# One core, a hybrid decoder layer: stage ends, the gate heads and the trunk in another order, and the compress weights loaded later

## The chip, the core and the metric

The kernel runs on one core of a Trainium2 chip. The metric is device time in microseconds for one launch; lower is better. A run before the change takes 2998.27 us (median of 3, 2996.59 to 3003.57).

## What is computed

One decoder layer over 1024 prompt tokens and 8 x 8 sample tokens (T = 1088 columns), model width 1024. Three branches read the same normalised input: a gated linear recurrence (HGRN2, 4 heads of 128), a state space model (S5) and sparse attention (NSA: compressed, selected and window keys). They are merged through three sigmoid gates, projected, and followed by a SwiGLU block. The lines that the change touches compute this:

```python
xn = rms_norm(x, w["norm_mix"])
(hq, hf, hi, hg, su, nq, kc, ..., ga, gb, gc) = jnp.split(xn @ w["w_in"], IN_OFFSETS, axis=-1)
...
o_hg, s_hg = hgrn2_scan(silu(hq), log_f, k_in, hi, s0)
o_a = rms_norm(o_hg, w["hg_out_norm"]) * silu(hg)
...
m = sigmoid(ga) * (o_a @ wb[0]) + sigmoid(gb) * (o_b @ wb[1]) + sigmoid(gc) * (o_c @ wb[2])
x = x + m @ w["w_out"]
gate, up = jnp.split(rms_norm(x, w["norm_ffn"]) @ w["w_gate_up"], [D_FF], axis=-1)
x = x + (silu(gate) * up) @ w["w_down"]
```

## The kernel before, in words

The kernel is a row of stages, each with its own instruction list per engine and its own semaphores: projection (to about 500 us), HGRN with the gate projection (508 to 961), compression of the cached keys (to about 1294), sample attention (to 1497), prompt attention (to 1878), trunk (to the end). A stage ends when all engines have met: POOL clears the stage's semaphores and releases the others (`stage_semaphores`, lines 82 to 98). Every engine works its list in order, and so does each queue that issues transfers: SP, ACT and POOL.

Every large product is three: a weight tile and an input are each split into a rounded part ("hi", made by ACT) and the rest ("lo", made by DVE or POOL), and TensorE does lo x hi, hi x lo and hi x hi. So a weight tile's way is: transfer, ACT hi, DVE lo, TensorE. Weights have two slots, and the products two sets of PSUM banks.

**Projection (`project_stage`).** The last feature rows (`stage`) are stored by POOL after the last products (lines 285 to 292). SP loads the first gate weight tile (`gates.w[:, 0]`, line 246) ahead for the next stage.

**HGRN (`hgrn_stage`).** A loop over 4 heads. The gate projection (24 tiles of weights) fills TensorE between the recurrence's small steps: each head has 6 tiles of 3 column pieces, 18 pieces of 24 products, put between the recurrence's levels. Five pieces open a head; the last one stands at its end, behind the head's outputs (L2373 to L2379, small products), the squares of them (ACT L2308) and the sum of the squares (TensorE L2385). A piece lies in one of three banks until ACT copies it out (L2286), so three pieces at most can be ahead of ACT. ACT's list for a head opens with the sigmoids of the head's raw rows and ends with the store of the head's output, which waits for DVE's normalisation. SP's list for a head is: raw rows (L2227), v rows, states, then the gate weights of 5 tiles and of the next head's first. `ahead_weights.load` (L819, 2 MB: the compress stage's first weights) stands between the third and the fourth head.

**Prompt attention (`prompt_attention_stage`).** POOL stores each head's rows (L1919) and waits for all stores before the stage ends. SP has loaded the trunk's first inputs ahead.

**Trunk (`trunk_stage`).** Parts one after the other on TensorE: transposes and the S5 output gate, MERGE (8 units of three branch products, 4 k-tiles each), OUT (8 units of 8 k-tiles), UP and DOWN twice. A unit of 8 k-tiles is 72 products. Each part's first unit waits for inputs that the part before it makes: `br_lo` (L2851) for branch 1, `in_lo` (L2896) for OUT, `in_lo` (L2926) scaled by the norm's gain for UP. UP also needs the sum of squares over all rows (L2722), its root and its reciprocal (L2935). POOL stores the last rows (L2641).

Of the kernel before, what the change touches and what calls it, by code (L numbers as in the profile page):

```python
# [11 lines left out]
P = 128  # L12
# [56 lines left out]
class GateWeights:  # L69


    def __init__(self, nc, ctx):
# [28 lines left out]
def project_stage(nc, gates, first_gate, x_t, g_mix, x, x_lo, x_hi, w_feat, w_tok, feat_out, tok_out, a_re, a_im, log_dt, b_in, c_in, d_in, h0_in, ident_in, s5_rows, h_prompt, h_sample):  # L101
# [9 lines left out]
    with ExitStack() as ctx:  # L111
# [78 lines left out]
        def _(sp):  # L190
# [55 lines left out]
            sp.dma_start(gates.w[:, 0], first_gate).then_inc(gate_in, 16)  # L246
# [11 lines left out]
            sp.wait_ge(S["h_stored"], 32)  # L258

        @block.gpsimd  # L260
        def _(pool):
# [23 lines left out]
            with pool.Fori(0, NF // 2) as i:  # L285
# [157 lines left out]
        def _(act):  # L443
# [91 lines left out]
            act.wait_ge(gate_in, 16)  # L535
# [1262 lines left out]
class GluInputs:  # L1798
# [5 lines left out]
    def __init__(self, nc, new_sem):  # L1804
# [8 lines left out]
        self.loaded = new_sem("glu_loaded")  # L1813

# [6 lines left out]
def prompt_attention_stage(nc, ahead, ahead_in, heads_t, qkv, tok, copies, copies_w, kt_cmp, v_cmp, ident_in, out_rows):  # L1821
# [7 lines left out]
    with ExitStack() as ctx:  # L1829
# [52 lines left out]
        def _(sp):  # L1882
# [25 lines left out]
            ahead.load(sp, *ahead_in)  # L1908

        @block.gpsimd  # L1910
        def _(pool):
# [5 lines left out]
            for h in range(NH):  # L1917
                pool.wait_ge(S["tile_set"], NT * (h + 1))
                pool.dma_start(out_rows[:, h * HD:(h + 1) * HD].rearrange("(n p) d -> p n d", p=P), out[:, h % 2]).then_inc(out_stored[h % 2], 16)  # L1919
            for x in range(2):  # L1920
                pool.wait_ge(out_stored[x], 16 * (NH // 2))
# [218 lines left out]
def hgrn_stage(nc, gates, ahead_weights, ahead_in, feat, tok, x_lo, x_hi, w_gates, lb_logits, out_gain, state_in, masks_in, ident_in, own_in, out_t, state_p, state_s):  # L2140
# [14 lines left out]
    with ExitStack() as ctx:  # L2155
# [33 lines left out]
        gw_in, g_out = [new_sem("hg_gw_in0"), new_sem("hg_gw_in1")], [new_sem("hg_g_out0"), new_sem("hg_g_out1")]  # L2189
# [21 lines left out]
        def _(sp):  # L2211
# [10 lines left out]

            def head(h, more):
# [51 lines left out]
        def _(act):  # L2275
# [12 lines left out]
            with act.Fori(0, NHG) as h:  # L2288
                act.wait_ge(S["raw_in"], (h + 1) * 48)
                act.wait_ge(S["sig_used"], h * 4 + 1)  # L2290
                act.activation(sig[:, 0], raw[:, 1], ACT.Sigmoid).then_inc(S["sig_done1"], 1)
                act.activation(sig[:, 1], raw[:, 1], ACT.Sigmoid, scale=-1.0).then_inc(S["sig_done1"], 1)
                act.wait_ge(S["sig_used"], h * 4 + 2)
# [3 lines left out]
                copy_gates(h, 0, AT_START + LEVELS)  # L2297
# [7 lines left out]
                copy_gates(h, AT_START + LEVELS, 3 * CHUNKS - 1)  # L2305
# [10 lines left out]
                act.dma_start(out_t[bass.ds(h * P, P), :], o[:]).then_inc(S["stored"], 16)  # L2316

        @block.tensor
        def _(pe):
# [12 lines left out]
            with pe.Fori(0, NHG) as h:  # L2332
# [48 lines left out]

                pe.wait_ge(S["sq_done"], h * 3 + 3)
# [4 lines left out]
                gate_pieces(h, 3 * CHUNKS - 1, 3 * CHUNKS)  # L2387
# [118 lines left out]
def trunk_stage(nc, glu, x_t, feat, a_t, c_rows, c_t, w_branch, w_out, w_gu, w_down, g_ffn, x1_t, y_t):  # L2506
# [5 lines left out]
    with ExitStack() as ctx:  # L2512
# [16 lines left out]
        in_lo, in_hi = act_in_r[:, 0], act_in_r[:, 1]  # L2529
# [21 lines left out]

        const_in, rows_in, c_in, br_in = sem("const_in"), sem("rows_in"), sem("c_in"), sem("a_in")
# [7 lines left out]
        in_hi_set, in_split = sem("in_hi_set"), sem("in_split")  # L2560
# [3 lines left out]
        r_in, added, y_out = [sem("r_in0"), sem("r_in1")], sem("added"), [sem("y_out0"), sem("y_out1")]  # L2564

# [4 lines left out]
        def _(sp):  # L2570
# [8 lines left out]

            sp.dma_start(rows, c_rows.rearrange("(n p) c -> p n c", p=P)).then_inc(rows_in, 16)  # L2580
# [25 lines left out]
            for h in range(2):  # L2606
# [14 lines left out]
                with sp.Fori(0, pairs - 1) as i:  # L2621
                    for s in range(2):
# [3 lines left out]
                        sp.dma_start(resid[:, s], x1_t[bass.ds(i * 256 + (s + 2) * P, P), :]).then_inc(r_in[s], 16)  # L2626

        @block.gpsimd
        def _(pool):
# [7 lines left out]
            for h, dst in ((0, x1_t), (1, y_t)):  # L2637
                with pool.Fori(0, KD // 2) as i:
# [3 lines left out]
            for s in range(2):  # L2642
                pool.wait_ge(y_out[s], 16 * KD)
# [512 lines left out]
```

## Time and profile before

| what | value |
|---|---|
| runs | 2996.59, 2998.27, 3003.57 us |
| the profiled execution | 2997.86 us, its span 2996.4 us, mean granted TensorE clock 0.952 |
| TensorE (PE) busy | 2792.1 us, 93% of the span |
| DVE, ACT, POOL busy | 1292.3, 838.2, 413.3 us |
| transfers | 307.03 MB, mean 102 GB/s |

How to read it: an engine's busy time is the time in which it had an instruction running; products are pipelined, so a busy TensorE can still run at half of its clock. The clock has two levels, 1.2 and 2.4 GHz, shown as granted shares 0.5 and 1. The view of waits names, for each line of an engine, what ended the idle time before it. A time from the span's start is written as a plain number of us.

### The profile page before, as it was taken

How to read it: one execution, taken by the hardware profiler on the slowest of the kernel's cores; microseconds unless marked ns; L12 is line 12 of the kernel's file. 1: busy time of each engine (PE TensorE's matmuls, PEld its weight loads, DVE VectorE, ACT ScalarE, POOL GpSimd, SP SyncE). 2: the span in 40 equal slices, each digit the busy share in tenths (PEclk: the TensorE clock that was granted, in tenths of full speed). 3: DMA queues.
4: the chain of work that ended last, by engine and by line, in shares of the span. 5: the costliest groups of instructions: out<-in, count | busy, mean ns of one | idle time of the engine just before them, and what ended most of it. 6: DMA issues, size and time to landing. Idle time of an engine off the chain costs nothing. (4 is left out here: it accounts for less than half of the span.)

```text
span 2996.4 us, 46646 instructions
## 1 busy us (share of the span) xinstructions
PE 2792.1 (93%) x17082; PEld 2562.1 (86%) x17082; DVE 1292.3 (43%) x3010; ACT 838.2 (28%) x1559; POOL 413.3 (14%) x560
## 2 busy tenths in 40 slices
PE   6999998999997899978859999899999999999998
PEld 5888998989987677745648888699989999999998
DVE  7555411443443586434446665445353331233321
ACT  4221111111111344434436655322132220111110
POOL 2111000221221433157500000000000000000000
PEclk8999999999998799989969988999999999999999
DMA  3222123133131677767431111333211113211122
GB/s 131 87 83 69 63 94 116 61 107 110 60 136 60 194 244 238 226 175 223 127 90 50 51 47 53 129 132 139 94 51 42 42 62 116 75 42 42 50 101 88
DMA packets 194061, 307.03 MB, mean 102 GB/s; under 512 B 41151, under 2 KB 146814, under 8 KB 191670
## 3 DMA queue, kind: packets, MB, share of 16 engines
q1 hardware_dynamic: 155106, 221.13, 23.2%
q0 software_dynamic: 20400, 63.59, 6.0%
q10 hardware_dynamic: 18404, 20.41, 2.1%
q8 instruction: 81, 1.33, 0.2%
q14 instruction: 70, 0.57, 0.1%
HBM read 239.78 MB, written 79.29 MB: 106 GB/s over the span
## 5 line engine op out<-in xcount | busy, mean ns | idle before, releaser
L2655 PE MATMUL tr_ps<-tr_act_in_r,tr_w_hi 128*128 128x364 f32 (+1 forms) x2496 | 488.0, 331 | 0.0
L2655 PEld LDWEIGHTS tr_ps<-tr_act_in_r,tr_w_hi 128*128 128x128 f32 x2496 | 429.5, 190 | 0.0
L2655 PE MATMUL tr_ps<-tr_wide_r,tr_w_hi 128*128 128x364 f32 (+1 forms) x1632 | 316.7, 329 | 0.0
L2655 PE MATMUL tr_ps<-tr_act_in_r,tr_w_r 128*128 128x364 f32 (+1 forms) x1248 | 278.8, 332 | 14.0 <-DVE tr_act_in_r L2896 6.9
L2655 PEld LDWEIGHTS tr_ps<-tr_wide_r,tr_w_hi 128*128 128x128 f32 x1632 | 278.2, 188 | 0.0
L2655 PEld LDWEIGHTS tr_ps<-tr_act_in_r,tr_w_r 128*128 128x128 f32 x1248 | 219.9, 190 | 15.4 <-issue 15.4
L64 PE MATMUL hg_ps<-tokens_hi,gw_lo 128*128 128x364 f32 (+1 forms) x576 | 195.7, 340 | 20.1 <-POOLq L93 8.0
L65 PE MATMUL hg_ps<-tokens_r,gw_hi 128*128 128x364 f32 (+1 forms) x576 | 191.0, 332 | 0.0
L66 PE MATMUL hg_ps<-tokens_hi,gw_hi 128*128 128x364 f32 (+1 forms) x576 | 190.7, 331 | 0.0
L2655 PE MATMUL tr_ps<-tr_wide_r,tr_w_r 128*128 128x364 f32 (+1 forms) x816 | 180.8, 330 | 3.3 <-DVE tr_wide_r L2851 3.3
L2747 ACT ACTIVATE tr_w_hi<-tr_w 128x1024 fp32r<-128x1024 f32 (+2 forms) x76 | 88.7, 1166 | 310.5 <-DMA tr_w<-w_down_in 184.9
L2838 DVE TENSOR_TENSOR tr_w_r<-tr_w,tr_w_hi 128x1024 fp32r<-128x1024 f32 (+2 forms) x76 | 103.7, 1364 | 150.5 <-ACT tr_w_hi L2747 150.2
L64 PE MATMUL np_ps<-wt_hi,tokens_r 128*128 128x388 f32 (+1 forms) x432 | 150.6, 349 | 15.8 <-DVE tokens_r L600 15.8
L1441 POOL DMA_DIRECT2D sa_v_pages<-cache_in x256 | 137.6, 537 | 87.9 <-issue 77.0
L65 PE MATMUL np_ps<-np_wt_r,tokens_hi 128*128 128x388 f32 (+1 forms) x432 | 147.5, 341 | 0.0
L66 PE MATMUL np_ps<-wt_hi,tokens_hi 128*128 128x388 f32 (+1 forms) x432 | 147.1, 341 | 0.0
L2655 PEld LDWEIGHTS tr_ps<-tr_wide_r,tr_w_r 128*128 128x128 f32 x816 | 142.0, 189 | 3.6 <-DVE tr_wide_r L2851 3.6
L1320 DVE TENSOR_TENSOR cc_raw_lo<-cc_ps,cc_raw_hi 128x256 fp32r<-128x256 f32 x264 | 98.2, 417 | 99.5 <-ACT cc_raw_hi L1126 99.4
L64 PEld LDWEIGHTS hg_ps<-tokens_hi,gw_lo 128*128 128x128 f32 x576 | 110.2, 191 | 25.1 <-ACT hg_g_stage L2286 13.3
L64 PE MATMUL cc_ps<-cc_raw_hi,cw_w_lo 128*128 128x512 f32 (+1 forms) x288 | 124.3, 432 | 4.6 <-DVE cc_raw_lo L1320 4.6
L1126 ACT ACTIVATE cc_raw_hi<-cc_ps 128x256 fp32r<-128x256 f32 x264 | 87.3, 385 | 138.9 <-PE cc_ps L1164 138.9
L2286 ACT ACTIVATE hg_g_stage<-hg_ps 128x364 f32<-128x364 f32 (+1 forms) x72 | 33.1, 472 | 285.5 <-PE hg_ps L66 285.5
(513 smaller groups left out, 5281.6 us busy)
## 6 DMA issues: line engine op xcount, KB each, us to landing
cc_pages<-cache_in SPq DMA_DIRECT2D x256, 128.0 KB, 3.1
tr_w<-w_gate_up_in SPq DMA_DIRECT2D x44, 512.0 KB, 3.5
sa_v_pages<-cache_in POOLq DMA_DIRECT2D x256, 64.0 KB, 2.5
proj_feat<-hg_g_stage POOLq DMA_DIRECT2D x24, 544.0 KB, 3.7
tr_act_in<-proj_feat SPq DMA_DIRECT2D x24, 544.0 KB, 5.6
gw<-w_gates_in SPq DMA_DIRECT2D x24, 512.0 KB, 3.9
sa_k_pages<-cache_in SPq DMA_DIRECT2D x192, 64.0 KB, 2.8
tr_w<-w_down_in SPq DMA_DIRECT2D x16, 704.0 KB, 4.0
```

The source lines that it names most:

```text
L64: pe.matmul(out, w_lo, x_hi, start=first, stop=False)
L65: pe.matmul(out, w_hi, x_lo, start=False, stop=False)
L66: return pe.matmul(out, w_hi, x_hi, start=False, stop=last)
L1126: last = act.activation(raw_hi[:, i % 2, g, :, 32 * m:32 * m + 32].rearrange("p j (u c) -> p u j c", u=2), ps[:, at % 4, :].rearrange("p ( ...
L1320: last = dve.tensor_tensor(dst, ps[:, at % 4, :].rearrange("p (u g c j) -> p u g j c", u=2, g=2, c=16)[:, :, g], hi, ALU.subtract)
L1441: pool.dma_start(v_pages[:, p % 2, h, 4 * n + a], cache[ids[a]][:, 384:512]).then_inc(v_in[p % 2], 16)
L2286: act.activation(g_stage[:, s, a:z], ps[:, 5 + c, 0:z - a], ACT.Copy).then_inc(g_copied, 1)
L2655: last = pe.matmul(ps[:, 3 * bs + c, 0:z - a], wp, xp[:, k, a:z], start=(k == 0 and n == 0), stop=(k == len(tiles) - 1 and n == 2))
L2747: act.activation(w_hi[:, s, 0:n], w[:, s, 0:n], ACT.Copy).then_inc(w_hi_set, 1)
L2838: dve.tensor_tensor(w_lo[:, s, 0:n], w[:, s, 0:n], w_hi[:, s, 0:n], ALU.subtract).then_inc(w_split, 1)
```

## The change

It leaves every product as it is and changes the order around six places. (1) Projection: the last two feature stores move from POOL to SP; nothing waits for them in this stage, and the next stage's SP waits for them before it loads raw rows. SP loads two gate weight tiles ahead, not one. (2) HGRN: in the first three heads the last gate piece goes between the outputs and the sum of squares; ACT makes the next head's first two sigmoids and copies its first two pieces before it stores this head's output; SP loads the next head's first two gate tiles at a head's end, and the compress weights behind the last head's raw rows, v rows and states. The fourth head is written out behind the loop. (3) Prompt attention: the last head's store moves to SP and is waited for in the trunk. (4) MERGE takes branch 2 before branch 1. (5) Around OUT and UP, ACT and DVE make the next part's inputs while the part before it still runs, with the rows of `in_hi` in another order so that they are free; the sum of squares goes before the last k-tile of UP's first unit into other banks, and UP's third weight tile is split before the reciprocal's users. (6) The last two stores move from POOL to SP.

```diff
@@ project_stage, SP and POOL @@
-            sp.dma_start(gates.w[:, 0], first_gate).then_inc(gate_in, 16)
+            for s in range(2):
+                sp.dma_start(gates.w[:, s], w_gates[s]).then_inc(gate_in, 16)
...
+            for s in range(2):
+                sp.wait_ge(f_copied_a, NF + s + 1)
+                sp.wait_ge(f_copied_v, NF + s + 1)
+                sp.dma_start(feat_out[(NF - 2 + s) * P:(NF - 1 + s) * P, :], stage[:, s]).then_inc(gates.last_feat, 16)
...
-            with pool.Fori(0, NF // 2) as i:
+            with pool.Fori(0, NF // 2 - 1) as i:
@@ prompt_attention_stage @@
             ahead.load(sp, *ahead_in)
+            sp.wait_ge(S["tile_set"], NT * NH)
+            sp.dma_start(out_rows[:, (NH - 1) * HD:].rearrange("(n p) d -> p n d", p=P), out[:, (NH - 1) % 2]).then_inc(ahead.last_rows, 16)
...
-            for h in range(NH):
+            for h in range(NH - 1):
@@ hgrn_stage, SP @@
+            sp.wait_ge(gates.last_feat, 32)
...
-                for m in range(1, CHUNKS + more):
+                if not more:
+                    ahead_weights.load(sp, *ahead_in)
+                for m in range(2, CHUNKS + more):
                     load_gate_weights(h, m)
...
-                head(h, 1)
-            ahead_weights.load(sp, *ahead_in)
+                head(h, 2)
             head(NHG - 1, 0)
@@ hgrn_stage, ACT @@
+            def forget_gates(h):
+                act.wait_ge(S["raw_in"], h * 48 + 48)
...
                 for n, (a, z) in enumerate(COLS):
                     act.activation(rstd[:, a:z], ps[:, n, 0:z - a], ACT.Square).then_inc(S["sq_done"], 1)
+                if more:
+                    copy_gates(h, LAST, LAST + 1)
                 act.wait_ge(S["var_set"], h + 1)
                 act.activation(rstd[:], rstd[:], ACT.Sqrt).then_inc(S["root"], 1)
-                copy_gates(h, 3 * CHUNKS - 1, 3 * CHUNKS)
...
+                if more:
+                    forget_gates(h + 1)
+                    copy_gates(h + 1, 0, 2)
                 act.wait_ge(S["out_set"], h + 1)
                 act.dma_start(out_t[bass.ds(h * P, P), :], o[:]).then_inc(S["stored"], 16)
@@ hgrn_stage, PE @@
                 last.then_inc(S["o_mm"], 1)
+                if more:
+                    gate_pieces(h, 3 * CHUNKS - 1, 3 * CHUNKS)
                 pe.wait_ge(S["sq_done"], h * 3 + 3)
...
                 last.then_inc(S["ssq_mm"], 1)
-                gate_pieces(h, 3 * CHUNKS - 1, 3 * CHUNKS)
@@ trunk_stage @@
-        in_lo, in_hi = act_in_r[:, 0], act_in_r[:, 1]
+        in_lo = act_in_r[:, 0]
+        HI_ROW = (6, 7, 0, 1, 2, 3, 4, 5)
+        in_hi = [act_in_r[:, 1, r] for r in HI_ROW]
+        ORDER = (0, 2, 1)
+        VAR_BANKS = (3, 7, 6)
...
+            sp.wait_ge(glu.last_rows, 16)
             sp.dma_start(rows, c_rows.rearrange("(n p) c -> p n c", p=P)).then_inc(rows_in, 16)
...
+            for s in range(2):
+                sp.wait_ge(added, 3 * KD - 1 + s)
+                sp.dma_start(y_t[(KD - 2 + s) * P:(KD - 1 + s) * P, :], resid[:, s]).then_inc(y_last, 16)
+            sp.wait_ge(y_last, 32)
...
+            out_unit(pairs - 1, 1, None, in_used)
...
+                    def square_sums(k):
+                        pe.wait_ge(in_split, KD + k + 1)
+                        if k == KD - 1:
...
+                            for bank, (a, z) in zip(VAR_BANKS, COLS[::-1]):
+                                last = pe.matmul(ps[:, bank, 0:z - a], ones[:], ssq[:, a:z], start=True, stop=True)
+                            last.then_inc(var_mm, 1)
...
@@ trunk_stage, ACT, UP's inputs @@
-            act.wait_ge(mm, 2 * KD + 2)
             for k in range(KD):
-                if k == KD - 1:
+                if k < KD - 1:
+                    act.wait_ge(in_used, k + 1)
+                else:
+                    act.wait_ge(mm, 2 * KD + 2)
                     act.wait_ge(added, KD)
@@ trunk_stage, DVE, UP's inputs @@
+            for k in range(KD - 1):
+                scaled_lo(k)
             add_out(pairs - 1, 1)
...
+            scaled_lo(KD - 1)
             sum_squares(pairs - 1, 1)
...
-                def up_chunk(i, n_next):
+                def up_chunk(i, n_next, weights_first=False):
+                    if weights_first:
+                        weights_lo(i, u0 + 2, 0, n_next)
```

How the order moves on the engines that wait or are waited for, at three places:

ACT at the end of an HGRN head, before (`hg_rstd` holds the squares and then the root, `hg_g_stage` a gate piece on its way out, `hg_sig` the sigmoids; the sigmoids of the next head open the loop's body):

```order
L2308 ACTIVATE hg_rstd<-hg_ps 128x512 x2
L2308 ACTIVATE hg_rstd<-hg_ps 128x64
L2310 ACT_TABLE_LOAD
L2310 ACTIVATE hg_rstd<-hg_rstd 128x1088
L2285 REGISTER_ALU
L2286 ACTIVATE hg_g_stage<-hg_ps 128x360
L2313 ISA
L2313 DMA hg_p_out<-hg_states 128x128
L2314 DMA hg_s_out<-hg_s_new 128x8x128
L2316 ISA
L2316 DMA hgrn_t<-hg_o 128x1088
```

and the same place in the changed kernel, from the state stores on:

```order
L2332 DMA hg_p_out<-hg_states 128x128
L2333 DMA hg_s_out<-hg_s_new 128x8x128
L2303 ISA
L2304 ISA
L2305 ACT_TABLE_LOAD
L2305 ACTIVATE hg_sig<-hg_raw 128x1088
L2306 ACTIVATE hg_sig<-hg_raw 128x1088
L2296 ISA
L2297 ISA
L2298 ACTIVATE hg_g_stage<-hg_ps 128x364
L2297 REGISTER_ALU
L2298 ACTIVATE hg_g_stage<-hg_ps 128x364
```

The next head's two sigmoids and the copies of its first two pieces now stand ahead of the store of this head's output (L2338 there), and behind a wait for the next head's raw rows.

SP between the third and the fourth HGRN head, before (`cw_` are the compress weights, `gw` gate weights) and then in the changed kernel:

```order
L2221 DMA gw<-w_gates_in 128x1024
L2241 REGISTER_ALU
L2241 COMPARE_AND_BRANCH
L819 DMA cw_w_49<-cmp_w_in 128x4096
L819 DMA cw_pe_cols<-cmp_pe_in 128x32
L2227 DMA hg_raw<-proj_feat 128x1088 x3
```

```order
L2230 DMA gw<-w_gates_in 128x1024
L2254 REGISTER_ALU
L2254 COMPARE_AND_BRANCH
L2238 DMA hg_raw<-proj_feat 128x1088 x3
L2243 DMA hg_v<-proj_tok 128x8x128
L2244 DMA hg_v<-proj_tok 64x128
L2247 DMA hg_state<-hg_state_in 128x8x128
L825 DMA cw_w_49<-cmp_w_in 128x4096
L825 DMA cw_pe_cols<-cmp_pe_in 128x32
```

The raw rows come first, and the 2 MB behind them; the last `gw` ahead of them is now that of the next head's second tile, which waits for the head's last piece.

DVE between MERGE's last unit and OUT, before (L2881 takes a branch product, L2884 and L2886 merge, L2838 splits a weight tile, L2896 makes `in_lo`) and then in the changed kernel, where these lines are L2943, L2948, L2950, L2902 and L2962:

```order
L2884 TENSOR_TENSOR tr_act_in<-tr_act_in 128x1088
L2886 TENSOR_TENSOR tr_act_in<-tr_act_in 128x1088
L2838 TENSOR_TENSOR tr_w_r<-tr_w,tr_w_hi 128x1024
L2896 TENSOR_TENSOR tr_act_in_r<-tr_act_in,tr_act_in_r 128x1088 x8
L2901 MEMSET tr_wide 128x1088
```

```order
L2962 TENSOR_TENSOR tr_act_in_r<-tr_act_in,tr_act_in_r 128x1088
L2943 TENSOR_TENSOR tr_act_in<-tr_act_in,tr_ps 128x728
L2943 TENSOR_TENSOR tr_act_in<-tr_act_in,tr_ps 128x360
L2948 TENSOR_TENSOR tr_act_in<-tr_act_in 128x1088
L2950 TENSOR_TENSOR tr_act_in<-tr_act_in 128x1088
L2962 TENSOR_TENSOR tr_act_in_r<-tr_act_in,tr_act_in_r 128x1088 x3
L2902 TENSOR_TENSOR tr_w_r<-tr_w,tr_w_hi 128x1024
```

Five of the eight tiles of `in_lo` are now made before the last product is taken, and the weight split stands behind all eight.

## Rows read from the trace of the kernel before

**Rows 1.** Waits of TensorE, 500 to 955 us: us in total, times, longest

```profile
PE hg_ps L2385 <- DVEq L2488: 12.2, 4, 3.0
PE hg_ps L64 <- POOLq L93: 8.0, 1, 8.0
PE hg_ps L64 <- ACT hg_g_stage L2286: 7.7, 3, 2.8
PE hg_ps L64 <- POOL gw_lo L2258: 4.4, 1, 4.4
```

**Rows 2.** Waits of TensorE, 1870 to 2230 us

```profile
PE tr_ps L2655 <- DVE tr_act_in_r L2896: 6.9, 1, 6.9
PE tr_ps L2670 <- PEq L98: 6.3, 1, 6.3
PE tr_ps L2655 <- DVE tr_wide_r L2851: 3.3, 1, 3.3
PE tr_ps L2655 <- DVE tr_act_in_r L2926: 3.2, 1, 3.2
PE tr_ps L2655 <- DVE tr_w_r L2838: 2.3, 1, 2.3
PE tr_ps L2655 <- DVEq L2933: 1.7, 1, 1.7
```

**Rows 3.** Busy time in stretches of HGRN; after POOL the granted clock, DMA share, GB/s

```profile
527.18:530.10 2.92, 2.92 (x10) 2.92 (x11) 2.78 (x3) 0.00 (x0) 0.40 (x1) 0.50 0.47 191
...
617.80:622.30 4.50, 4.50 (x8) 2.43 (x9) 0.40 (x1) 0.00 (x0) 0.00 (x0) 0.50 0.50 138
```

**Rows 4.** The same view, stretches behind the trunk's waits

```profile
1936.38:1939.80 3.42, 3.42 (x11) 3.42 (x12) 1.64 (x3) 1.15 (x1) 0.00 (x0) 0.51 0.00 0
2083.05:2086.60 3.55, 3.55 (x12) 3.55 (x13) 3.55 (x4) 3.55 (x5) 0.00 (x0) 0.50 0.87 373
2184.35:2189.00 4.65, 4.65 (x19) 4.65 (x20) 4.65 (x4) 4.65 (x6) 0.00 (x0) 0.63 0.32 129
2216.18:2219.70 3.52, 3.52 (x12) 3.52 (x13) 2.43 (x3) 0.69 (x1) 0.00 (x0) 0.52 0.20 64
```

**Rows 5.** The chain that ended last, in order of time: start, us, what

```profile
2076.27 3.09 DMA tr_w<-w_out_in
...
2202.59 6.95 DVE tr_rstd L2935
...
2216.18 771.46 PE tr_ps L2655 x4608
```

**Rows 6.** Line L111, the end of the projection stage: POOL's drain, in ns

```profile
L111 POOLq DRAIN  x1: 1049/1049/1049, 505.6 to 505.6; - x1
```

**Rows 7.** Line L289, POOL's feature stores at 485 to 520 us

```profile
DMA to landing us min/median/max: 3.0/3.0/3.0
```

**Rows 8.** Line L1829, the end of prompt attention: POOL's drain

```profile
L1829 POOLq DRAIN  x1: 707/707/707, 1883.0 to 1883.0; - x1
```

**Rows 9.** Line L1919, POOL's store of the last head's rows

```profile
DMA to landing us min/median/max: 3.2/3.2/3.2
```

**Rows 10.** Timeline of ACT at the first head's end: start, us, instruction, idle before

```profile
614.78 1.20 ACT L2308 ACTIVATE hg_rstd<-hg_ps 128x512 f32<-128x512 f32 x3 [8.97 <-PE hg_ps L2379]
...
633.78 1.28 ACT L2291 ACT_TABLE_LOAD   x1 [7.10 <-DVE hg_o L2496]
635.07 1.11 ACT L2291 ACTIVATE hg_sig<-hg_raw 128x1088 f32<-128x1088 f32 x1
...
640.45 1.18 ACT L2286 ACTIVATE hg_g_stage<-hg_ps 128x364 f32<-128x364 f32 x3
```

**Rows 11.** Line L2227, the second head's raw rows (595 to 612 us)

```profile
DMA to landing us min/median/max: 6.6/7.4/8.7
```

**Rows 12.** Line L819, the compress weights' two transfers

```profile
DMA to landing us min/median/max: 9.7/10.0/10.2
```

**Rows 13.** Line L2512, the end of the trunk: POOL's drain

```profile
L2512 POOLq DRAIN  x1: 2012/2012/2012, 2993.0 to 2993.0; - x1
```

More of the change, by code:

```diff
@@ L2292, in _, with head @@
                 act.activation(sig[:, 1], raw[:, 1], ACT.Sigmoid, scale=-1.0).then_inc(S["sig_done1"], 1)
+            def head(h, more):
                 act.wait_ge(S["sig_used"], h * 4 + 2)
@@ L2330, in gate_pieces, with head @@
                     done.then_inc(g_mm, 1)
-            with pe.Fori(0, NHG) as h:
+            def head(h, more):
                 gate_pieces(h, 0, AT_START)
@@ L2386, in _ @@
                 last.then_inc(S["ssq_mm"], 1)
-                gate_pieces(h, 3 * CHUNKS - 1, 3 * CHUNKS)
+                if not more:
+                    gate_pieces(h, 3 * CHUNKS - 1, 3 * CHUNKS)
+            with pe.Fori(0, NHG - 1) as h:
+                head(h, True)
+            head(NHG - 1, False)
         @block.vector
@@ L2642, in _, with products @@
             for s in range(2):
-                pool.wait_ge(y_out[s], 16 * KD)
+                pool.wait_ge(y_out[s], 16 * (KD - 1))
         @block.tensor
         def _(pe):
-            def products(bs, ws, tiles, hi, lo, at_tile=None):
+            def products(bs, ws, tiles, hi, lo, at_tile=None, used=None):
                 for k, wk in enumerate(tiles):
@@ L2886, in merge_chunk, with merged_lo @@
                 dve.tensor_tensor(flat(merged[:, bass.ds(i * 2 + s, 1)]), side(s)[:, 0], side(s)[:, 2], ALU.add).then_inc(merged_set, 1)
+            def merge_chunk(i, s, n_next):
+                dve.wait_ge(sig, i * 2 + (s + 1))
+                for j in range(3):
+                    take_product(i, s, j)
+                merge(i, s)
                 weights_lo(i, u0 + 2, s, n_next)
+            def merged_lo(first, last):
+                for k in range(first, last):
+                    dve.wait_ge(in_hi_set, k + 1)
+                    dve.tensor_tensor(in_lo[:, k], merged[:, k], in_hi[k], ALU.subtract).then_inc(in_split, 1)
             with dve.Fori(0, pairs - 1) as i:
@@ L2919, in _, with scaled_lo @@
                     sum_squares(i, s)
+            def scaled_lo(k):
+                dve.wait_ge(in_hi_set, KD + k + 1)
+                dve.scalar_tensor_tensor(out=in_lo[:, k], in0=wide[:, k], scalar=gain[:, k:k + 1], in1=in_hi[k], op0=ALU.mult, op1=ALU.subtract).then_inc(in_split, 1)
             add_out(pairs - 1, 0)
             sum_squares(pairs - 1, 0)
+            dve.wait_ge(const_in, 16)
+            for k in range(KD - 1):
+                scaled_lo(k)
             add_out(pairs - 1, 1)
-            dve.wait_ge(const_in, 16)
-            for k in range(KD):
-                dve.wait_ge(in_hi_set, KD + k + 1)
-                dve.scalar_tensor_tensor(out=in_lo[:, k], in0=wide[:, k], scalar=gain[:, k:k + 1], in1=in_hi[:, k], op0=ALU.mult, op1=ALU.subtract).then_inc(in_split, 1)
+            scaled_lo(KD - 1)
             sum_squares(pairs - 1, 1)
             dve.wait_ge(var_mm, 1)
-            for banks, row in bank_parts(1, rstd):
-                dve.tensor_scalar(row, banks, 1.0 / D, EPS, ALU.mult, ALU.add)
+            for bank, (a, z) in zip(VAR_BANKS, COLS[::-1]):
+                last = dve.tensor_scalar(rstd[:, a:z], ps[:, bank, 0:z - a], 1.0 / D, EPS, ALU.mult, ALU.add)
+                if bank == VAR_BANKS[0]:
+                    last.then_inc(set_free[1], 1)
             dve.drain().then_inc(var_set, 1)
-            dve.sem_inc(set_free[1], 1)
             dve.wait_ge(root, 1)
```

145 lines of the change are left out of this document (85 added, 60 removed).

## The prediction

> **What bounds the kernel now.** I read the busy times first (in the table above): TensorE is busy for 2792.1 of 2996.4 us, so about 204 us of the span are its waits, and what an order of instructions can give back lies there or in stretches where its clock is low. So the view of TensorE's waits comes next, cut to the places that the change touches. In HGRN and at its door the reader sees four causes [rows 1]: 12.2 us in four waits for the sum of squares (3.05 each, one at each head's end), 8.0 us at the door itself, 7.7 us in three waits for ACT to copy a gate piece out, and 4.4 us for the second gate weight tile. From the end of prompt attention to the third unit of UP there are six more [rows 2]: 6.9, 6.3, 3.3, 3.2, 2.3 and 1.7 us. That is 56.0 us of waits. The big waits elsewhere (the doors of the compress stage, of sample attention and of prompt attention) stand in stages whose order is not touched; I leave them as they are.
>
> Then the granted clock in the stretch behind each wait. Behind the wait for the weight tile TensorE works at share 0.50 for 2.92 us, behind the sum of squares' wait at 0.50 for 4.50 us [rows 3]; behind the trunk's waits it stands at 0.51, 0.50, 0.63 and 0.52 [rows 4]. Work at half clock costs as much again as it would take: (1 - share) x length, so 1.5 us behind the weight tile and, in the trunk, 1.7, 1.8, 1.7 and 1.7. Where the wait goes and dense work stands on both sides, I count this too as gone.
>
> Unit prices: 4608 products in 771.46 us [rows 5] are 0.167 us each, so a gate piece (24) takes 4.0 us, a k-tile (9) 1.5, a unit (72) 12.0.
>
> **The change, part by part** (against the profiled execution's 2997.86 us; the span is 1.5 us less, the median of the runs 0.4 us more).
>
> *Door of HGRN.* Before, the last feature store is issued by POOL, takes 3.0 us to land [rows 7], and then POOL drains for 1.05 us [rows 6] before the engines may meet. After, SP issues it and the next stage's SP waits. TensorE's 8.0 us shrink by 3.0 + 1.1 = **4.1**; nothing (another straggler holds the door) and the whole 8.0 bound it, and I take the two measured pieces because the rest is the meeting itself, which stays. Raw rows are asked for earlier than before, not later, since SP too starts earlier.
>
> *Second gate tile.* It is now in place before the stage starts, and POOL splits it while TensorE has three pieces (12 us) of the first: 4.4 + 1.5 of half clock = **5.9**. The additional 0.5 MB in the projection go on SP ahead of feature weights that have a unit of 12 us to arrive; cost nothing.
>
> *Three heads' ends.* The wait for the sum of squares is filled with the last gate piece in three heads of four (3 x 3.05 = 9.2), and the copies of the next head's first pieces no longer stand behind this head's output store, where ACT reached them at 640.45 [rows 10] (7.7). Together 16.9. New in exchange: SP asks for the next head's raw rows only after the last piece, because the load of the next head's second gate tile stands ahead of them and waits for it; and ACT's copies wait for these rows. Reckoned from the end of the small products, 614.75 (ACT starts its squares there [rows 10]): the clock is low there already, so I give the last piece 6.0 us, half of its work at half clock. Rows asked at +6.1, the third 1.4 later, landing 8.7 after that [rows 11]: +16.2. The state stores of 0.58 MB that ACT issues meanwhile share the transfer engines; I add 0.8: +17.0. Table load 1.28 and two sigmoids 1.1 each [rows 10]: +20.5, first copy +21.0. TensorE meanwhile: sum of squares 1.9 to +7.9, three pieces to +19.9. So it waits about 1.1 to 1.3 us for the first copy, 3.9 in three heads. Half clock after the small products costs about what it cost before (2.25 us, [rows 3]), since they, not the wait, precede its fall. The term is 16.9 - 3.9 = **13.0**. Its bounds: 16.9 if the rows land 2 us sooner (the fastest of them took 6.6, [rows 11]), and a loss of 17 if they land 10 us later, as transfers beside the compress weights would [rows 12]; I stand near the first, because the 8.7 was measured with the same companions, a gate tile and a feature store. DVE's next chain, normalisation then the recurrence's decay, is not late: the normalisation is put back by about 2 us, and the head's first level is wanted only after five pieces, 20 us.
>
> *Compress weights.* Left ahead of the fourth head's raw rows they would now add some 10 us [rows 12] to a chain that has no slack left. Behind them they cost nothing: what they can hold up is the fourth head's third gate tile, wanted about 24 us later, and they themselves are wanted only in the next stage, some 100 us on.
>
> *Door of the trunk.* As above, 3.2 landing [rows 9] + 0.7 drain [rows 8] = **3.9** of 6.3, between nothing and 6.3. The attention rows are then asked for about 1.5 us sooner than before while TensorE comes 3.9 sooner; it does 8 us of transposes and 8 us of S5 products before it wants them.
>
> *MERGE, branch 2 before 1.* The wait for `br_lo` of branch 1 is 3.3 [rows 2]; branch 2 is 6 us of work with its inputs ready. 3.3 + 1.7 = **5.0**.
>
> *OUT.* 6.9 + 1.8 = **8.7**. Now TensorE waits for the transfer of OUT's second weight tile, 3.09 us [rows 5], since DVE splits that tile ahead of `in_lo`. After, five tiles of `in_lo` are ready when MERGE ends (7.5 us of products), the sixth comes about 6.5 us after the end and the others 1.3 apart. The second tile is wanted at +12 and ready at about +10.4.
>
> *UP.* The seven first tiles are made under OUT's last unit; the eighth is ready 7 us into UP's first unit and wanted at 10.5: 3.2 + 1.7 = **4.9**. The sum of squares before the last k-tile frees the second bank set in time: **1.7**. The third tile is split before anything waits for the reciprocal's result: 2.3 + 1.7 = **4.0**. This is the tightest: the reciprocal takes 6.95 us [rows 5], and the third unit's banks come free some 0.5 us before they are wanted.
>
> *End.* The last stores go out from SP, so POOL's drain of 2.01 us [rows 13] is over long before: **2.0**, between nothing and 2.7. The Trainium skill (Trainium Kernel Development and Optimization, Key Constraints) says that transfers from SP, ACT and POOL run on the same engines and that another issuing engine only saves issue time; by that rule this term is 0 and the sum 2946.7. The drain row speaks against it: what is saved is not in the transfer.
>
> Sum: 4.1 + 5.9 + 13.0 + 3.9 + 5.0 + 8.7 + 4.9 + 1.7 + 4.0 + 2.0 = 53.2, and 2997.86 - 53.2 = **2944.7 us**.
>
> **Rivals.**
> 1. *The rows come too late.* The heads' ends give nothing: 2957.7. Against it stands the landing of 8.7; for it, that three engines now issue transfers within 6 us. Needs rows about 4 us later than I take.
> 2. *DVE becomes the trunk's bound.* Splits, products and scaled tiles are packed into the last 12 us of each part; if half of the trunk's inner gain (24.3) comes back as new waits, 2956.9. DVE's low busy share (43% overall) speaks against it, the slack of 0.5 us in UP for it.
> 3. *The clock does not come back.* All waits close but the half-clock spells (8.4) stay elsewhere: 2953.1. The spells follow waits in rows 4 closely, so this is unlikely.
> 4. *The moved stores save only their issue*, because another engine is as late as POOL: 4.1 + 3.9 + 2.0 less, 2954.7. For the end of the kernel the Trainium skill's page named above would have it so.
> 5. *Slower.* One mechanism: SP's queue. In each of three heads everything behind the second gate tile's load (rows, v, states) waits for the last piece, and if the rows take long, each us later costs 3 us in all. It is slower than before by over 6 us from a lateness of about 20 us per head (59.2 / 3) beyond what I take, at 22 us for instance 3011. The longest companions took 10.2 us [rows 12], so it would need two such in a row.
>
> **How the numbers follow.** Chances: forecast 0.70 (2936 to 2951), rival 1 0.10, rival 2 0.08, rival 3 0.05, rival 4 0.04, rival 5 and anything like it 0.03. The low end is the sum with no wait for the rows (3.9), the stores' issue latencies gone too (about 2) and a us of clock per head: 2936. The high end takes in rivals 1 to 4, whose times lie within 2953 to 2958: I stop at 2957. A measurement tells 0.2%, 6 us, from no change. All cases but rival 5 lie further below than that; it is split between slower and the band, with a little left for several rivals at once: faster 0.95, same 0.03, slower 0.02.
>
> **What would show it.** Right: of the waits in rows 1 only one sum of squares (3 us, the fourth head) and a door of about 4 us are left, with at most about 1.3 us per head for `hg_g_stage`; in the trunk none of `in_lo`, `br_lo` and the third tile's split is left, and the door is 2.4 us; the mean clock rises; TensorE's busy time falls by the half-clock terms only. Wrong: waits of over 3 us before the fourth piece of a head that end with ACT's copies, with the raw rows landing more than 12 us after they were asked for; new waits on `set_free` in UP's third unit; a low clock in the middle of the trunk without a wait before it.

## The result and the profile after

The changed kernel takes 2933.09 us (median of 4 runs, 2923.51 to 2936.29) where the kernel before takes 3000.92 beside it (4 runs, 2996.59 to 3007.45): ratio 0.9767, 95% interval 0.9736 to 0.9797, so faster by 61 to 79 us. The forecast was 2944.7 with a range of 2936 to 2957: the direction and most of the steps held, but the time lies 11.6 us below the forecast and 2.9 below the range. The profiled execution is the fastest of the four, 2923.51, with a span of 2922.0 and a mean granted clock of 0.966 (before: 2996.4 and 0.952).

The waits of TensorE in the changed kernel from 495 to 965 us (us in total, times, longest), which answer to [rows 1]; the first line is the door of the compress stage, which is not touched:

```profile
PE cc_ps L1214 <- DMA st_ident<-ident_in: 12.5, 1, 12.5
PE hg_ps L64 <- POOLq L94: 3.6, 1, 3.6
PE hg_ps L2415 <- DVEq L2523: 3.0, 1, 3.0
...
PE hg_ps L64 <- ACT hg_g_stage L2298: 2.1, 2, 1.2
PE hg_ps L64 <- POOL gw_lo L2270: 1.2, 1, 1.2
```

A door is TensorE's wait between the last product of one stage and the first of the next. The door of HGRN is 3.6 in place of 8.0, one sum of squares is left of four (the fourth head's), the second gate tile's wait is gone, and each of three heads' ends has a new wait of 1.0 to 1.2 us, two that end with ACT's copies and one that ends with POOL's split of a gate tile. From 1830 to 2230 us, where [rows 2] stood, the same view has only the door and four short waits behind it (two lines), none in MERGE, OUT or UP:

```profile
PE tr_ps L2718 <- PEq L99: 2.4, 1, 2.4
PE tr_ps L2718 <- DVE tr_act_in L2919: 0.8, 3, 0.3
PE tr_ps L2726 <- DVE tr_act_in L2919: 0.5, 1, 0.5
```

The chain that ended last shows the same thing: where it used to leave TensorE for a transfer and a reciprocal [rows 5], it now stays on TensorE to the last product, with UP's sum of squares (1.94 us) between two blocks of products. The columns are start, us, what:

```profile
1880.21 250.92 PE tr_ps L2701 x1503
2131.13 1.94 PE tr_ps L2774 x6
2133.07 783.21 PE tr_ps L2701 x4689
```

ACT's timeline at the first head's end, against [rows 10]: the squares start when the small products end (603.52), the last piece's copy follows 5.6 us later, the table load for the next head's sigmoid waits for the rows, and the first two copies run at 623.64, 20.1 us after the squares began:

```profile
603.52 1.20 ACT L2324 ACTIVATE hg_rstd<-hg_ps 128x512 f32<-128x512 f32 x3 [7.94 <-PE hg_ps L2407]
609.13 0.47 ACT L2298 ACTIVATE hg_g_stage<-hg_ps 128x360 f32<-128x360 f32 x1 [4.41 <-PE hg_ps L66]
...
620.33 1.28 ACT L2305 ACT_TABLE_LOAD   x1 [6.74 <-DMA hg_raw<-proj_feat]
...
623.64 0.82 ACT L2298 ACTIVATE hg_g_stage<-hg_ps 128x364 f32<-128x364 f32 x2
```

One gain was not forecast. In the view of busy time by stretches (length, busy us of TensorE, its weight loads, VectorE, ACT and POOL, granted clock, DMA share, GB/s), HGRN, sample attention, prompt attention and the trunk from TensorE's first instruction to its last were before:

```profile
508.54:961.54 453.00, 428.69 (x2660) 409.56 (x2660) 188.91 (x305) 74.64 (x125) 92.20 (x70) 0.95 0.27 92
1304.64:1497.43 192.79, 164.15 (x1308) 102.03 (x1308) 81.35 (x214) 83.79 (x145) 133.67 (x249) 0.90 0.67 191
1528.33:1878.25 349.92, 333.69 (x2288) 302.99 (x2288) 211.01 (x1063) 204.46 (x607) 6.25 (x7) 0.90 0.15 48
1884.57:2987.63 1103.06, 1084.93 (x6362) 1065.24 (x6362) 366.79 (x370) 217.66 (x188) 12.53 (x24) 0.99 0.23 81
```

and in the changed kernel:

```profile
504.92:932.25 427.33, 420.92 (x2660) 405.53 (x2660) 192.31 (x305) 74.57 (x125) 92.43 (x70) 0.98 0.28 97
1274.70:1465.80 191.10, 163.98 (x1308) 102.14 (x1308) 81.44 (x214) 83.51 (x145) 133.32 (x249) 0.91 0.68 193
1496.99:1835.53 338.54, 321.34 (x2288) 292.26 (x2288) 210.26 (x1063) 203.90 (x607) 6.24 (x7) 0.94 0.15 49
1837.97:2916.26 1078.29, 1076.97 (x6362) 1058.87 (x6362) 366.22 (x371) 206.93 (x179) 11.97 (x23) 1.00 0.23 83
```

HGRN is 25.7 us shorter (forecast 5.9 + 13.0 = 18.9) and the trunk 24.8 (24.3). But prompt attention, in whose loop not one TensorE, VectorE or ACT instruction is changed, is 11.4 us shorter as well, at the same count of instructions and a granted clock of 0.94 in place of 0.90. TensorE's busy time falls by 28.0 us (2792.1 to 2764.1), 12.3 of them in prompt attention, so the sign that it falls by the half-clock terms only (8.4) did not come out. The experiments had to say two things: whether that 11.4 belongs to the change, and why the heads' ends gave more than their waits.

### The profile page after: what moved, and what is told of

Its sections match the earlier page's. It is cut to its first block and busy times, and to the rows that moved or that the text cites. A ratio compares the mean times of both kernels' runs of the same rounds, so it can differ in the third digit from the quotient of the medians.

```text
span 2922.0 us, 46545 instructions
## 1 busy us (share of the span) xinstructions
PE 2764.1 (95%) x17082; PEld 2542.0 (87%) x17082; DVE 1291.3 (44%) x3011; ACT 826.6 (28%) x1550; POOL 407.8 (14%) x555
## 5 line engine op out<-in xcount | busy, mean ns | idle before, releaser
L2902 DVE TENSOR_TENSOR tr_w_r<-tr_w,tr_w_hi 128x1024 fp32r<-128x1024 f32 (+2 forms) x76 | 103.6, 1364 | 146.4 <-ACT tr_w_hi L2801 145.8
L64 PEld LDWEIGHTS hg_ps<-tokens_hi,gw_lo 128*128 128x128 f32 x576 | 110.5, 192 | 11.6 <-POOLq L94 3.9
```

Source lines behind the costliest of these rows:

```text
L64: pe.matmul(out, w_lo, x_hi, start=first, stop=False)
L2902: dve.tensor_tensor(w_lo[:, s, 0:n], w[:, s, 0:n], w_hi[:, s, 0:n], ALU.subtract).then_inc(w_split, 1)
```

## The experiments

Theory A on HGRN: the last gate piece does not only fill the wait; dense work right behind the small products also ends the spell of half clock (1.2 of 2.4 GHz) sooner. Theory B: the spell is shorter for another reason. Theory P on prompt attention: its spells are not fixed by the program. Theory Q: the change quickens it. This table has, for every kernel run, TensorE's two doors and three stretches (first to last instruction of the stage) and the time from its last instruction to the span's end, in us, all read from the traces; "order" means the order of the query tiles, below. Where an expectation gives 370 to 381 us for prompt attention, the stage's own door of 31 us is in it.

| kernel | HGRN's door | HGRN | prompt attention | trunk's door | trunk | end |
|---|---|---|---|---|---|---|
| before | 8.0 | 453.0 | 349.9 | 6.3 | 1103.1 | 8.7 |
| changed | 3.6 | 427.3 | 338.5 | 2.4 | 1078.3 | 5.8 |
| changed, again | 3.6 | 434.5 | 345.4 | 2.4 | 1078.3 | 5.8 |
| gate part alone | 3.6 | 433.5 | 348.8 | 6.3 | 1103.7 | 8.8 |
| trunk part alone | 8.0 | 454.5 | 357.0 | 2.4 | 1078.8 | 5.8 |
| last piece back | 3.6 | 456.5 | 338.3 | 2.4 | 1078.3 | 5.8 |
| rows first | 3.6 | 430.2 | 345.8 | 2.4 | 1078.3 | 5.8 |
| delay of 6 us | 3.6 | 433.8 | 345.8 | 2.4 | 1078.3 | 5.8 |
| delay of 12 us | 3.6 | 433.6 | 354.5 | 2.4 | 1078.3 | 6.7 |
| compress weights first | 3.6 | 439.4 | 342.0 | 2.4 | 1079.0 | 5.8 |
| stores alone | 3.6 | 456.8 | 338.3 | 2.4 | 1102.4 | 6.2 |
| before, new order | 8.0 | 453.3 | 340.9 | 6.3 | 1102.5 | 8.7 |
| changed, new order | 3.6 | 433.2 | 335.1 | 2.4 | 1078.3 | 5.8 |
| rows first, new order | 3.6 | 429.8 | 333.7 | 2.4 | 1078.1 | 5.8 |

**The two parts alone.** The gate stage's part on the kernel before, with everything of the trunk and of prompt attention's last store left as it was; and the reverse.

> The kernel before with the gate stage's part alone (second gate tile fetched in the projection, last feature store from SP, copies and last piece moved, compress weights behind the last head's rows). My sum: 4.1 + 5.9 + 13.0 = 23.0 us less than before. Theory A (the last gate piece, dense work right behind the small products, also brings the clock back sooner: spell of half clock at each of three heads' ends 3.4 us in place of 10.2): about 30 us less, HGRN itself 427 us in place of 453. Prompt attention, whose code is the same: theory P (its clock spells are a matter of when the stage starts) any time between 370 and 381 us; theory Q (the change quickens it through the stages before it) 370 us as in the changed kernel.

> The kernel before with the trunk's part alone (its orders, its door, the last stores from SP). My sum: 3.9 + 5.0 + 8.7 + 4.9 + 1.7 + 4.0 + 2.0 = 30.2 us less than before; the changed kernel's trunk and door showed 31.7 less. HGRN stays at 453 us with four waits of 3.05 us and spells of 10.2 us at half clock. Prompt attention: theory P any time between 370 and 381 us, theory Q 381 us as before, since nothing ahead of it is changed.

Measured: the gate part alone 2964.74 us against 2992.31 (ratio 0.9891, 0.9858 to 0.9924), the trunk's part alone 2972.86 (0.9918, 0.9886 to 0.9951). HGRN with the gate part is 433.5 us, not 427; the trunk's own stretches fall as they do in the full change. Prompt attention takes 348.8 with the gate part and 357.0 with nothing changed ahead of the stage and only its own last store moved, 7 us more than before: theory Q falls as the source of the 11.4. A part of a few us can't be excluded: with the old tile order, the eight profiles with the gate part average 344.9 and the three without it 348.4. The trunk's part gives 31 us at the trunk, its door and the end and prompt attention takes 7 back in that profile, so its total alone would have misjudged it.

**The same kernel again.** No edit.

> The changed kernel once more, nothing edited. Theory P (how many spells of half clock fall on prompt attention, and how long those at the heads' ends last, is not fixed by the program): this profile shows other counts and lengths than the first one (two spells of 10.2 us in the second half of prompt attention's way and 3.4 us at each head's end), TensorE's stretch in prompt attention is not 338.5 us but anything from 338 to 357, HGRN 427 to 433. Theory F (the program fixes them): the same spells, 338 and 427 us.

Measured: 2935.16 us against 2989.59 (ratio 0.9805, 0.9779 to 0.9831). Theory P stands: HGRN 434.5 in place of 427.3, prompt attention 345.4 in place of 338.5, and the projection stage 496.9 in place of 493.8, from the same program. The three heads' ends in stretches of 20 us, in the first profile of the changed kernel (granted clock third from the right):

```profile
600.40:620.40 20.00, 20.00 (x108) 18.85 (x109) 9.80 (x7) 4.15 (x7) 2.83 (x3) 0.91 0.49 162
706.20:726.20 20.00, 20.00 (x108) 18.85 (x108) 9.65 (x7) 4.15 (x7) 2.13 (x3) 0.91 0.49 163
812.00:832.00 20.00, 20.00 (x108) 18.85 (x108) 9.67 (x7) 4.30 (x7) 1.27 (x2) 0.91 0.48 161
```

in the second:

```profile
604.10:624.10 20.00, 20.00 (x108) 18.87 (x108) 9.97 (x7) 4.07 (x6) 2.01 (x3) 0.91 0.49 160
709.90:729.90 20.00, 20.00 (x99) 18.81 (x99) 7.58 (x7) 4.07 (x6) 0.57 (x1) 0.83 0.35 115
815.70:835.70 20.00, 20.00 (x94) 18.58 (x93) 4.12 (x7) 4.07 (x6) 0.57 (x1) 0.74 0.21 59
```

and before, one of three ends that share its busy time of TensorE and its clock:

```profile
609.00:629.00 20.00, 16.95 (x78) 14.51 (x79) 7.52 (x7) 4.07 (x6) 1.43 (x2) 0.74 0.28 73
```

At 0.91 half clock takes (1 - 0.91) x 20 = 1.8 us, at 0.74 5.2. Before, 3.05 us of the low stretch were the wait itself, so its cost in work was about 5.2 - 3.05 / 2 = 3.7. The six ends with the piece in place cost 1.8 four times, 3.4 and 5.2, 2.6 on average. Four more profiles have the same heads (the gate part alone, both delays, the changed kernel with the new order), and in each the three ends stand at 0.83, 0.91 and 0.83, as here with the gate part alone:

```profile
602.70:622.70 20.00, 20.00 (x99) 18.92 (x100) 9.67 (x7) 4.07 (x6) 2.04 (x3) 0.83 0.47 158
709.20:729.20 20.00, 20.00 (x107) 18.86 (x108) 9.91 (x7) 4.07 (x6) 2.67 (x3) 0.91 0.49 164
815.60:835.60 20.00, 20.00 (x99) 18.87 (x99) 8.68 (x7) 4.07 (x6) 0.57 (x1) 0.83 0.44 142
```

Over all eighteen ends the cost is 2.8 on average, against 3.7 at each of the nine ends in the three kernels with the old gate order (before, trunk alone, before with the new order: all 0.74). So some 0.9 us a head are gained, unevenly.

**The last piece back.** Behind the sum of squares, on TensorE and on ACT:

```diff
-                if more:
-                    gate_pieces(h, 3 * CHUNKS - 1, 3 * CHUNKS)
                 pe.wait_ge(S["sq_done"], h * 3 + 3)
...
-                if not more:
-                    gate_pieces(h, 3 * CHUNKS - 1, 3 * CHUNKS)
+                gate_pieces(h, 3 * CHUNKS - 1, 3 * CHUNKS)
```

> The changed kernel with the last gate piece of every head put back behind the sum of squares on TensorE and ACT; all else as changed. Waits: the sum of squares 3.05 us again in all four heads, and the copy of the next head's first pieces about 1.9 us later than TensorE's wish, since the rows are asked for after that piece: about 5 us for each of three heads, 15 in all. Theory A (dense piece ends the half-clock spell): the spells at these ends grow from 3.4 to 10.2 us again, 3.4 us more each, 25 us in all, HGRN 452 us. Theory B (the spell is short because the wait of 2.6 us for ACT's copies behind it is gone, or for another reason): spells stay near 3.4 us, 15 us in all, HGRN 442 us.

Measured: 2952.51 us (ratio 0.9870, 0.9842 to 0.9898); HGRN 456.5, which is 24 more than the 432.7 that six kernels with the whole gate part and the rows' order unedited average. Theory A said 25 over 427, B 15. Its waits, and the three heads' ends in stretches of 20 us:

```profile
PE hg_ps L2410 <- DVEq L2517: 12.2, 4, 3.0
...
PE hg_ps L64 <- ACT hg_g_stage L2298: 11.6, 3, 4.8
```

```profile
600.30:620.30 20.00, 16.95 (x79) 14.52 (x79) 7.47 (x7) 4.07 (x6) 0.57 (x1) 0.74 0.07 18
716.40:736.40 20.00, 16.95 (x87) 14.64 (x87) 10.25 (x8) 4.07 (x6) 0.57 (x1) 0.83 0.25 70
829.00:849.00 20.00, 16.95 (x78) 14.57 (x79) 8.61 (x7) 4.07 (x6) 0.57 (x1) 0.74 0.10 23
```

The sum-of-squares waits are back (9.2 us more) and those for the next pieces' banks are 11.6 in place of 4.2 on average, 7.4 more, which leaves some 7 us for the clock. The smaller part of these 7 lies at the ends themselves: without the wait's half they cost 3.7, 1.9 and 3.7, 0.9 more in all than three average ends with the piece in place. Most of it, 5.1, is new half clock behind each of the three longer waits for the copies, at which the kernel before kept its full clock; the first of them:

```profile
634.10:637.50 3.40, 3.40 (x13) 3.40 (x12) 2.06 (x2) 1.66 (x3) 0.57 (x1) 0.50 0.20 81
```

So the piece's place is worth the wait, the time at which the rows can be asked for, and some clock. But the total near theory A's 25 is in part luck, and that dense work as such ends the spell sooner is not shown: theory B (the wait for the copies behind it is gone) stands beside it. Stores alone, below, has the piece in its old place too, and its ends cost 1.9 each and the half clock behind the copies' waits 1.7 each, together what the ends cost before.

**Rows first.** SP asks for the next head's raw rows ahead of the second gate tile:

```diff
                 for m in range(2, CHUNKS + more):
+                    if m == CHUNKS + 1:
+                        load_rows(h + 1)
                     load_gate_weights(h, m)
```

> The changed kernel with the next head's raw rows asked for ahead of its second gate tile, so that they no longer wait for the last piece. If the new waits of 1.15, 0.97 and 1.24 us come from the late rows alone, as my sum had it, they go: 3.4 us less. If the second tile's split on POOL is as late (it ended the third of them), 1 to 2 us less. Rival: transfers asked for during the small products slow the others, and nothing is gained.

Measured: 2929.50 us (ratio 0.9781, 0.9758 to 0.9804). All three new waits are gone (the `cc_` lines are the compress stage's):

```profile
PE cc_ps L1214 <- DMA st_ident<-ident_in: 12.6, 1, 12.6
PE cc_ps L1170 <- POOL cc_paired L1044: 4.8, 3, 2.4
PE hg_ps L64 <- POOLq L94: 3.6, 1, 3.6
PE hg_ps L2420 <- DVEq L2528: 3.0, 1, 3.0
```

The waits inside the stage are 4.2 us less than the average of six, but HGRN, 430.2, is only 2.5 less, partly since its three ends all stand at 0.83. The late rows made the new waits; POOL's split did not make the third by itself; the total can't tell 2 to 3 us from nothing.

**Compress weights first.** Their loads ahead of the last head's rows again:

```diff
-                if not more:
-                    ahead_weights.load(sp, *ahead_in)
...
+            ahead_weights.load(sp, *ahead_in)
             head(NHG - 1, 0)
```

> The changed kernel with the compress weights' loads put back ahead of the last head's raw rows. My prediction priced this at some 10 us: the rows of the fourth head land that much later, and the wait for ACT's copy behind the third head's end grows from 1.2 to about 11 us. Rival: the transfers run beside each other and the rows are late by less than 3 us.

Measured: 2943.90 us (ratio 0.9832, 0.9800 to 0.9864), HGRN 439.4, 6.7 over the average. The waits for ACT's copies are 10.5 in all with one of 7.4 at the third head's end:

```profile
PE hg_ps L64 <- ACT hg_g_stage L2297: 10.5, 3, 7.4
```

That end waited 1.2 before, so the price is 6.2 us. The rows do come behind the weights, whose transfers were asked for first and have landed by 837.8, before the first of the rows at 839.1. The last head's rows took

```profile
DMA to landing us min/median/max: 11.2/13.5/14.5
```

against, in the changed kernel,

```profile
DMA to landing us min/median/max: 5.1/7.9/9.1
```

The rows are later by 5.6 (medians) and not by the weights' whole 10: their first packet comes 8.9 us after they were asked for in place of 1.9, and their packets then take 6.2 us in place of the 7.6 that they take beside POOL's store of gate rows. So the move of these loads was needed, my 10 was too high, and the rival (less than 3 us) falls too.

**A delay ahead of prompt attention.** Five and ten fillings of a score buffer on VectorE, which put its first product 6 and 12 us later:

```diff
+            for _ in range(5):
+                dve.memset(s_sel[:, 0], 0.0)
+                dve.drain()
             queries_lo(0)
```

> The changed kernel with five fillings of a score buffer ahead of the first head's queries on VectorE in prompt attention, about 5 us of delay at the door of that stage and no other edit. If only the delay counts: 5 us more, TensorE's stretch in prompt attention as in the changed kernel. Theory P: the stretch changes by more or other than that, between 338 and 357 us, since its spells of half clock fall otherwise.

> As the kernel with five fillings, with ten: about 10 us of delay at the door. If only the delay counts: 10 us more. Theory P: the stretch of TensorE in prompt attention again lies anywhere from 338 to 357 us and does not follow the delay.

Measured: 2943.62 us (ratio 0.9835, 0.9800 to 0.9870) and 2958.82 (0.9873, 0.9840 to 0.9905), with 345.8 and 354.5 in the stage. Over the repeat's 2935.16, run beside them, that is 8.5 and 23.7 us for delays of 6 and 12, so "only the delay counts" misses for the second. But since the unedited kernel has 338.5 and 345.4 in the stage, one profile each can't say whether the delay moved the spells. The misses teach less than the repeat did.

What a spell costs there is plain in two heads of the kernel before, neighbours with the same work:

```profile
1665.30:1705.90 40.60, 38.51 (x285) 35.14 (x285) 26.23 (x135) 25.60 (x76) 0.89 (x1) 0.98 0.15 49
1705.90:1750.20 44.30, 42.59 (x288) 38.61 (x287) 26.40 (x134) 25.71 (x76) 0.89 (x1) 0.89 0.13 42
```

About 4 us for a head at 0.89. Over the eleven profiles with the old tile order the stage runs from 338.3 to 357.0.

**Stores alone.** The kernel before, with only the last stores of three stages issued by SP and, at the two doors, waited for by the next stage's SP.

> The kernel before with nothing but its last stores moved: the last two feature tiles, the last head's attention rows and the last two output tiles are issued by SP in place of POOL, and the next stage's SP waits for the landing. My prediction: 4.1 + 3.9 + 2.0 = 10.0 us less, the door of HGRN about 3.9 us in place of 8.0 and that of the trunk about 2.4 in place of 6.3. By the Trainium skill's sentence that another issuing engine only saves issue time (my rival 4): doors of 8.0 and 6.3 us as before, time as before.

Measured: 2987.31 us against 2995.23 (12 runs; ratio 0.9976, 0.9958 to 0.9994): about 7 us less, with an interval of 2 to 13 that does not tell 7 from my 10. The doors are as forecast, but the wait behind the first is longer than in [rows 1]:

```profile
PE hg_ps L64 <- POOL gw_lo L2268: 7.9, 1, 7.9
PE hg_ps L64 <- POOLq L94: 3.6, 1, 3.6
```

TensorE comes 4.4 us sooner and then waits 3.5 us longer for the second gate tile. It starts on that tile 23.7 us after the projection's last product, before 26.6, so 2.9 of the 4.4 get through; a part of the longer wait is that the pieces ahead of it ran at full clock here and for 4.5 us at half clock before. So the door's 4.1 is earned in full only together with that tile's early load; my sum had them as independent. Rival 4 falls: the doors shrank by 4.4 and 3.9 and the end by 2.6. The sentence of the Trainium skill (Trainium Kernel Development and Optimization, Key Constraints) on which it drew says that issuing transfers from several engines concurrently saves only the sequencer's issue time. Read as a rule for the last transfer of a block it does not hold here: POOL's drain goes and, at the doors, the wait for the landing leaves the block. No run here changes the engine and keeps the place of that wait at a door, so the two are not told apart there.

**A new order of the query tiles**, on three kernels:

```diff
-        ORDER = tuple(range(NT))
+        ORDER = (0, 6, 7, 1, 4, 5, 2, 3)
```

> The kernel before with another order of the query tiles in prompt attention, 0, 6, 7, 1, 4, 5, 2, 3 in place of 0 to 7. In the traces a head takes 40.3 us at full clock and 44.2 with a spell of half clock, and the spells begin among the small tiles at a head's start, where TensorE waits up to 0.7 us four times in 13 us. Theory S (the run of small tiles lets the clock fall): with them spread no spells come after the stage's first 60 us, TensorE's stretch in prompt attention is 335 us or less in every profile, and the runs scatter less than the 19 us from 2987 to 3006. Rival: every drop from a large tile to a small one leaves TensorE waiting for the larger one's softmax, heads take over 42 us.

> The changed kernel with the same new order of query tiles. Theory S as for the kernel before with it; then the difference between these two is what the change itself brings without the scatter of prompt attention's clock. By my sum 53.2 us, by the stretches of the traces so far (door 4.4, HGRN 21, trunk and its door 31.7) 57.

> Rows asked for ahead of the second gate tile, and the new order of query tiles, both on the changed kernel: a candidate that should beat both kernels. By the waits that the rows-first kernel no longer showed (3.4 to 4.8 us) that much less than the changed kernel with the new order; by the rival nothing.

Measured: 2986.83 us (ratio 0.9971, 0.9956 to 0.9986), 2929.99 (0.9796, 0.9773 to 0.9819) and 2920.60 (0.9769, 0.9749 to 0.9790), all against 2995.23. Theory S is half right: the stage takes 340.9, 335.1 and 333.7 in place of 345.9 on average, but spells remain (so 340.9 missed the 335), and the runs scatter as much as ever, 2977 to 2996. The difference between changed and before with this order is 56.8 us by the medians, with runs of the changed one from 2924 to 2940. The last one is the fastest kernel here, its median 14 us under that of the changed kernel's nine runs, which were not run beside it. The changed kernel with the new order was run beside it: against that, HGRN is 3.4 us shorter, as expected, and the median 9.4 lower, but the intervals of the two ratios overlap.

## Why the forecast was too high

The waits went as forecast. By the table's means, with HGRN 453.6 in the three profiles with the old gate order and its old door, and 432.7 in the six with the new one, and the trunk 1102.9 and 1078.3: door of HGRN 4.4, HGRN 21.0, door of the trunk 3.9, trunk 24.6, end 3.0. That makes 56.9. The pair with the new tile order measured 56.8; with such scatter, agreement to 0.1 is luck. The forecast's 53.2, point by point:

- *Door of HGRN* 4.1: 4.4, but in full only with the second tile in place.
- *Second gate tile* 5.9 and *three heads' ends* 13.0: 21.0 for 18.9. The chain for the rows came out as worked out: last piece 5.6 us (I took 6.0), third row's landing at +16.7 (17.0 with the stores), new waits 1.0 to 1.2 (1.3). TensorE's waits inside the stage fell by 17.1 on average (24.4 to 7.2) where the forecast had 17.4 (4.4 + 13.0), so the excess is not in the waits. The step that failed here is the sentence "Half clock after the small products costs about what it cost before": it cost some 3.7 us a head and now costs 2.8 on average, 0.9 a head that the sum put at nothing. Why it is less, whether by the dense work or by the copies' wait that is gone, stays open.
- *Compress weights*: nothing, as said; left in place they would have cost 6, not 10.
- *Door of the trunk* 3.9: 3.9.
- *MERGE, OUT, UP* 5.0 + 8.7 + 4.9 + 1.7 + 4.0 = 24.3: 24.6. Every wait of [rows 2] behind the door is gone and the mean clock of the trunk is 1.00, so rivals 2 and 3 fall. The runs confirm the sum of these terms, not each by itself.
- *End* 2.0: 3.0. I counted the drain; the issue goes as well. POOL began it 0.7 us after VectorE's last sum and needed 0.53, SP begins at once and needs 0.35.
- Rivals 1 and 5, rows too late: rows that land 5.6 us later (weights first, by the medians) cost one head 6.2 us; nothing here came near the 20 of rival 5.

So 3.7 us of the 11.6 are terms mis-sized; with them alone the forecast would have been 2941.0, well inside the range. What put the time outside is a second step, "stages whose order is not touched; I leave them as they are": it gave those stages no spread, neither in the base nor in the range. The base was one profiled execution, 2997.86; 39 other runs of the kernel before lie from 2986.8 to 3006.2, and their median, 2994.7, is 3.2 us lower. Both together would have put the forecast at 2937.8. And the four runs of the changed kernel were on the low side, above all the profiled one, whose HGRN is the shortest of the six and whose prompt attention is near the low end of eleven profiles; all nine runs have a median of 2934.6. My range took its low end from the terms alone. A range for this kernel has to add some 10 us either way for untouched stages.

What also stays open: why one head of prompt attention gets a spell and its neighbour with the same instructions none, in one execution and not in the next.

## What to carry to other kernels

Before crediting a change with a stage's gain, compare that stage's length and granted clock in a second profile of the same kernel; here untouched code moved by up to 19 us. Fill a wait behind small products with other work rather than only shorten it, and look at what the end of that work triggers (here the request for the next rows). A door opened earlier is worth only as much as the next thing behind it is early too: cost such terms together. Where a total comes out near a theory's number, check in the trace that it is made up as the theory says.

## What was unexpected of the hardware

- TensorE's half-clock spells in identical code are not repeatable: three heads' ends at 0.91, 0.91 and 0.91 in one profile of a kernel, 0.91, 0.83 and 0.74 in the next.
- A spell in prompt attention costs 4 us a head (44.3 for 40.6), and the same 2288 products took from 338.3 to 357.0 us.
- With POOL as the issuer of a block's last store, its drain (1.0, 0.7 and 2.0 us, [rows 6, 8, 13]) follows the landing, and at the end of the trunk the issue comes later. Moving three such stores to SP gave 4.4, 3.9 and 2.6 us at the places where they ended; at the first two the wait for the landing (3.0 and 3.2 us, [rows 7, 9]) moved to the next stage as well.
- Rows asked for behind 2 MB of weights on the same queue came behind them, 5.6 us later and not the 10 us that the weights took.
